# Expert results scattered by row, their area cleared earlier, and an embedding product cut into half tiles

### What does this kernel compute?

```python
def hier_moe(h, router_g, router_g_b, router_e, router_e_b, w_up, w_down):
    # h: (512, 2048). Top-1 of 4 groups, then top-2 of its 8 experts: 1024 (token, expert) pairs over 32 experts
    ...
    def expert_block(args):
        xb, e = args
        gate, up = jnp.split(xb @ w_up[e], 2, axis=-1)      # w_up[e]: 2048 x 1024
        return (jax.nn.silu(gate) * up) @ w_down[e]         # w_down[e]: 512 x 2048
    ...
    return jax.ops.segment_sum(y, tok_sorted, num_segments=T)

# in reference():
    x = x + hier_moe(...)
    gate = jax.nn.sigmoid(rms_norm(x) @ ple_gate[i])
    x = x + rms_norm((p[i] @ ple_proj[i]) * gate, ple_norm_g[i])   # p: 512 x 256, ple_proj: 256 x 2048
```

### What does the change do?

Three things change. (1) In the expert turns the 64 result rows are written by an indirect transfer issued by GpSimd, in pieces of half a row (4 KB) whose index per partition is computed once from the number of tokens of each expert; a slot that no token takes gets an index out of bounds, and the transfer leaves it out. (2) The area of those rows in DRAM (32 x 64 x 8 KB) is filled with zeros during the time mixing, by one transfer per turn of that stage. (3) `p @ ple_proj` is made in 32 tiles of 128x256, one in each expert turn from turn 2 on and three in the last one, and all 31 turns after the first are written out where a loop ran before for turns 1 to 14.

```diff
@@ time_mix @@
+        zeros = st.sb("zeros", [P, BANK])
...
+            cleared_rows = clear_rows.rearrange("(q r) (b n) -> q (r b) n", q=P, n=BANK)
+            PART = cleared_rows.shape[1] // PAIRS
             for g in range(PAIRS):
...
                 if g < PAIRS - 1:
                     load(g + 2, weights.COUNT, 6)
+                if g == 0:
+                    sp.wait_ge(sem["zeros_set"], 1)
+                sp.dma_start(cleared_rows[:, g * PART:(g + 1) * PART, :],
+                             zeros[:].unsqueeze(1).to_broadcast([P, PART, BANK])).then_inc(sem["cleared"], 16)
+            sp.wait_ge(sem["cleared"], 16 * PAIRS)
@@ experts @@
-    TILES = x_rows.shape[1] * CB
-    FIRST = E - TILES
+    HALF = BANK // 2
+    FIRST, PIECES = 2, 2 * x_rows.shape[1] * CB
+
+    def pieces(i):
+        first = i - FIRST
+        return range(first, first + 1) if i < E - 1 else range(first, PIECES)
...
+        def stored_before(i, extra):
+            return i * 32 - E * 16 if extra else i * 16
         def turns(eng, turn):
             turn(0, 0, 0, True)
-            with eng.Fori(1, FIRST - 1) as i:
-                turn(i, i, i * SLOTS, False)
-            for i in range(FIRST - 1, E):
+            for i in range(1, E):
                 turn(i, i, i * SLOTS, False)
@@ TensorE @@
             def embed(i):
-                c, t = divmod(i, NT)
+                c, n = divmod(i, 2 * NT)
+                t, half = divmod(n, 2)
...
+                if i > E - FIRST - 1:
+                    pe.wait_ge(sem["embed_kept"], i)
                 for k in range(loads.KP):
-                    ins = pe.matmul(ps[:, 0, :], loads.p_T[:, k, t * P:(t + 1) * P], loads.weights[:, c % 2, k, :],
+                    ins = pe.matmul(ps[:, 0, 0:HALF], loads.p_T[:, k, t * P:(t + 1) * P],
+                                    loads.weights[:, c % 2, k, half * HALF:(half + 1) * HALF],
                                     start=(k == 0), stop=(k == loads.KP - 1))
@@ ScalarE, end of a turn @@
                 if not first:
-                    act.wait_ge(sem["stored"], i * 32)
-                signal(act, act.activation(y[:, 1, :], ps[:, 5, :], ACT.Copy), sem["y_kept_s"], i + 1)
+                    act.wait_ge(sem["stored"], stored_before(i, extra))
+                ins = act.activation(y[:, 1, :], ps[:, 5, :], ACT.Copy)
+                if not extra:
+                    ins.then_inc(sem["y_kept_s"], 1)
+                    return
...
+        @block.gpsimd
+        def _(pool):
+            halves = y_dram.rearrange("s (c n) -> (s c) n", c=2)
+            pool.wait_ge(sem["rows_ready"], 1)
+            for i in range(E):
+                pool.wait_ge(sem["y_kept_v"], i + 1)
+                pool.wait_ge(sem["y_kept_s"], i + 1)
+                pool.indirect_dma_start(out=halves, out_offset=bass.IndirectOffsetOnAxis(ap=row_at[:, i:i + 1], axis=0),
+                                        in_=y[:].rearrange("p b n -> p (b n)"), in_offset=None,
+                                        bounds_check=halves.shape[0] - 1, oob_is_err=False
+                                        ).then_inc(sem["stored"], 16)
@@ VectorE, in turn 0 @@
+            def number_rows():
+                do = Chain(v, sem["row_steps"])
+                do(v.tensor_scalar(half[:], R["own_index"][:], SLOTS + 0.5, None, ALU.is_gt))
+                do(v.scalar_tensor_tensor(place[:], half[:], -float(SLOTS), R["own_index"][:], ALU.mult, ALU.add))
+                do(v.scalar_tensor_tensor(lead[:], place[:], 2.0, half[:], ALU.mult, ALU.add))
+                do(v.tensor_scalar(beyond[:], R["count"][:], place[:, 0:1], None, ALU.is_lt))
+                do(v.scalar_tensor_tensor(row_f[:], beyond[:], float(BEYOND), R["expert_row"][:], ALU.mult, ALU.add))
+                v.tensor_scalar(row_at[:], row_f[:], lead[:, 0:1], None, ALU.add).then_inc(sem["rows_ready"], 1)
```

More of the change, by code:

```diff
@@ L945, in ahead, with time_mix @@
                 sp.dma_start(self.params[:, n, :], a.rearrange("(g p) -> p g", p=P)).then_inc(self.par_in, 16)
-def time_mix(nc, C, norm_parts, weights, w2, a2, g2, mixed_T, width):
+def time_mix(nc, C, norm_parts, weights, w2, a2, g2, mixed_T, width, clear_rows):
     norm_h, norm_l = norm_parts
@@ L999, in time_mix @@
         state = st.sb("state", [P, NC, CHUNK])
+        zeros = st.sb("zeros", [P, BANK])
         ps = st.psum()
-        names = ("high", "low", "multiplied", "w2_in", "g2_in", "zeroed",
+        names = ("high", "low", "multiplied", "w2_in", "g2_in", "zeroed", "zeros_set", "cleared",
                  "lora_step", "lora_ready", "raw_ready", "shift_steps",
@@ L1368, in _ @@
             do.go(v.memset(state[:], 0.0))
+            v.memset(zeros[:], 0.0).then_inc(sem["zeros_set"], 1)
             do.go(v.memset(eps[:, 0:1], 1e-12))
@@ L1916, in route @@
         slot_f, over, order, take, slot_at = (R[n] for n in ("slot_f", "over", "order", "take", "slot_no"))
-        count = st.sb("count", [P, E])
+        count = R["count"]
         ones_row = st.sb("ones_row", [P, NB * E])
@@ L1959, in _ @@
             do.go(pool.iota(R["own_index"][:], [[0, 1]], base=1, channel_multiplier=1, **kw))
+            do.go(pool.iota(R["expert_row"][:], [[2 * SLOTS, E]], base=-2, channel_multiplier=0, **kw))
             do(pool.memset(ones_row[:], 1.0))
@@ L2038, in _ @@
             do.wait()
+BEYOND = 1 << 20
 class ExpertWeights:
@@ L2089, in experts @@
         y = st.sb("y", [P, 2, BANK])
+        half, place, lead = (st.sb(n, [P, 1]) for n in ("half", "place", "lead"))
+        beyond, row_f = st.sb("beyond", [P, E]), st.sb("row_f", [P, E])
+        row_at = st.sb("row_at", [P, E], I32)
         ps = st.psum()
         sem = {n: st.sem(n) for n in ("gain_in", "take_steps", "take", "gathered", "x_in", "x_turned", "items_ready",
-                                      "item_steps", "item_ready", "item_turned",
-                                      "x_scaled", "up_used", "up_done",
+                                      "item_steps", "item_ready", "item_turned", "rows_ready",
+                                      "x_scaled", "up_used", "up_done", "row_steps",
                                       "sigmoid", "gated", "hidden", "hid_turned", "hid_kept", "down_used",
@@ L2111, in turns @@
                         expert = eng.value_load(R["item_expert"][0:1, ds(i, 1)], min_val=0, max_val=E - 1)
-                        turn(i + E, expert, (i + E) * SLOTS, False)
+                        turn(i + E, expert, (i + E) * SLOTS, False, True)
                     eng.nop()
@@ L2121, in _, with turn @@
             loads.ahead(sp)
-            def turn(i, expert, row, first):
+            def turn(i, expert, row, first, extra=False):
                 if first:
                     return
-                if isinstance(i, int) and i > FIRST and (i - FIRST) % NT == 0 and (i - FIRST) // NT + 1 < CB:
+                if isinstance(i, int) and i > FIRST and (i - FIRST) % (2 * NT) == 0 and (i - FIRST) // NT // 2 + 1 < CB:
                     sp.wait_ge(sem["embedded"], i - FIRST)
-                    loads.load(sp, (i - FIRST) // NT + 1)
+                    loads.load(sp, (i - FIRST) // NT // 2 + 1)
                 for n in range(UP):
@@ L2159, in embed @@
             def embed(i):
-                c, t = divmod(i, NT)
-                if t == 0:
+                c, n = divmod(i, 2 * NT)
+                t, half = divmod(n, 2)
+                if n == 0:
                     pe.wait_ge(loads.weights_in[c % 2], 16 * (c // 2 + 1))
@@ L2175, in turn_x @@
                 if isinstance(i, int) and i > FIRST:
-                    pe.wait_ge(sem["embed_kept"], i - FIRST)
+                    pe.wait_ge(sem["embed_kept"], pieces(i - 1)[-1] + 1)
                 for b in range(2):
@@ L2204, in turn @@
                 if isinstance(i, int) and i >= FIRST:
-                    embed(i - FIRST)
+                    for piece in pieces(i):
+                        embed(piece)
                 gather(i + 1, 0)
@@ L2251, in turn @@
                 if isinstance(i, int) and i >= FIRST:
[L2252 to L2255, removed]
+                    for piece in pieces(i):
+                        n, half = divmod(piece, 2)
+                        c, t = divmod(n, NT)
+                        act.wait_ge(sem["embedded"], piece + 1)
+                        act.activation(emb[:, t, (2 * c + half) * HALF:(2 * c + half + 1) * HALF], ps[:, 0, 0:HALF],
+                                       ACT.Copy).then_inc(sem["embed_kept"], 1)
                 keep_gathered(i + 1)
@@ L2258, in turn @@
                 if not first:
-                    act.wait_ge(sem["stored"], i * 32)
-                signal(act, act.activation(y[:, 1, :], ps[:, 5, :], ACT.Copy), sem["y_kept_s"], i + 1)
+                    act.wait_ge(sem["stored"], stored_before(i, extra))
[3 more added lines that the diff above has]
+                    return
+                signal(act, ins, sem["y_kept_s"], i + 1)
```

(10 more changed lines are left out.)

### What does the profiler show before the change?

How to read it: one execution, slowest core, us unless ns; L and a number is a source line. 1 busy time by engine, 2 the same in 40 slices (tenths; PEclk the granted TensorE clock), 3 DMA queues, 4 the chain that set the end, 5 groups by cost and what they waited for, 6 DMA issues and landing times. The chain is left out here.

```text
span 2583.2 us, 39082 instructions
## 1 busy us (share of the span) xinstructions
PE 2393.6 (93%) x15752; PEld 1417.9 (55%) x15753; DVE 922.3 (36%) x1961; ACT 737.3 (29%) x1231; POOL 404.5 (16%) x501
## 2 busy tenths in 40 slices
PE   6989998999999999879959999999999999995997
PEld 5867776766776667657743333333333333332886
DVE  3234443444444443445452111111111111113776
ACT  4137775232232222255420000000000000001764
POOL 2022222634545444200000000000000000001000
PEclk9999999999999999879979999999999999997999
DMA  6322231211111110075559999999999999996655
GB/s 225 126 63 71 66 77 47 67 45 43 44 45 45 44 45 18 3 246 190 167 210 361 422 422 421 422 422 422 421 421 415 420 416 420 421 421 254 221 183 183
DMA packets 213745, 579.60 MB, mean 224 GB/s; under 512 B 31360, under 2 KB 120192, under 8 KB 161152
## 3 DMA queue, kind: packets, MB, share of 16 engines
q1 hardware_dynamic: 206752, 544.49, 55.4%
q0 software_dynamic: 1728, 16.25, 1.8%
q10 hardware_dynamic: 5120, 16.78, 1.6%
HBM read 546.56 MB, written 30.93 MB: 224 GB/s over the span
## 5 line engine op out<-in xcount | busy, mean ns | idle before, releaser
L2197 PE MATMUL moe_ps<-moe_w_up,moe_x_T 128*64 128x512 f32 x2048 | 448.2, 593 | 17.6 <-DMA moe_w_up<-in_w_up 16.8
L2197 PEld LDWEIGHTS moe_ps<-moe_w_up,moe_x_T 128*64 128x64 f32 x2048 | 145.5, 137 | 314.0 <-issue 276.2
L2145 PE MATMUL moe_ps<-x_rows,take 128*64 128x512 f32 x1056 | 242.4, 601 | 14.7 <-PEq L45 14.7
L2222 PE MATMUL moe_ps<-moe_w_down,moe_hid_T 128*64 128x512 f32 x1024 | 232.2, 595 | 0.0
L1061 PE MATMUL mix_ps<-norm_high,mix_w_high 128*128 128x512 f32 x384 | 179.7, 468 | 11.2 <-POOL mix_w_low L1567 9.8
L2422 POOL DMA_INDIRECT tail_y<-expert_rows,slot x8 | 8.1, 1009 | 1070.7 <-POOLq L45 1034.5
L2315 DVE TENSOR_TENSOR moe_hid<-moe_sig,moe_ps 128x256 f32<-128x256 f32 x32 | 13.5, 421 | 447.5 <-ACT moe_sig L2246 447.5
L2145 PEld LDWEIGHTS moe_ps<-x_rows,take 128*64 128x64 f32 x1056 | 72.2, 138 | 156.0 <-issue 156.0
L1061 PE MATMUL mix_ps<-norm_high,mix_w_low 128*128 128x512 f32 x384 | 152.2, 396 | 0.0
L1061 PE MATMUL mix_ps<-norm_low,mix_w_high 128*128 128x512 f32 x384 | 152.2, 396 | 0.0
L2222 PEld LDWEIGHTS moe_ps<-moe_w_down,moe_hid_T 128*64 128x64 f32 x1024 | 70.7, 137 | 131.7 <-issue 127.9
(11 more groups left out here) (390 smaller groups left out, 4268.4 us busy)
## 6 DMA issues: line engine op xcount, KB each, us to landing
moe_w_up<-in_w_up SPq DMA_DIRECT2D x128, 2048.0 KB, 23.4
moe_w_down<-in_w_down SPq DMA_DIRECT2D x64, 2048.0 KB, 19.9
out_weights<-in_w_out SPq DMA_DIRECT2D x64, 512.0 KB, 3.7
tail_weights<-in_ple_gate SPq DMA_DIRECT2D x64, 512.0 KB, 4.8
mix_w_rkv<-in_w_in SPq DMA_DIRECT2D x52, 512.0 KB, 3.9
attn_w_qk<-in_w_in SPq DMA_DIRECT2D x16, 1024.0 KB, 5.7
expert_rows<-moe_y ACTq DMA_DIRECT2D x64, 256.0 KB, 7.4
values_weights<-in_w_in SPq DMA_DIRECT2D x8, 1024.0 KB, 14.5
```

Of the source, the lines that this page charges most:

```text
L2145: ins = pe.matmul(ps[64 * c:64 * c + 64, 6 + b, :], take[:, t, :], x_rows[:, t, (2 * c + b) * BANK:(2 * c + b + 1) * BANK], start=(t == 0) ...
L2197: ins = pe.matmul(ps[64 * c:64 * c + 64, 2, :].rearrange("p (a f) -> p a f", a=2), x_T[:, k, :], cols[:, :, c, :], start=(k == 0), stop=(k ...
L2222: ins = pe.matmul(ps[64 * c:64 * c + 64, 4 + b, :], hid_T[:, f % 2, f // 2, :], w_d[:, n, s, (2 * c + b) * BANK:(2 * c + b + 1) * BANK], s ...
```

### What were the times without the change?

| what | value |
|---|---|
| median of 3 runs | 2582.13 us (2580.44 to 2585.01) |
| the profiled execution | 2585.37 us, span 2583.2 us |
| busy PE / DVE / ACT / POOL | 2393.6 / 922.3 / 737.3 / 404.5 us |
| HBM written, whole span | 30.93 MB |
| `expert_rows<-moe_y` transfers | 64 of 256 KB, 7.4 us from issue to landing |
| `moe_w_up`, `moe_w_down` transfers | 128 and 64 of 2048 KB |
| first and last gating product of the experts (L2316, 32 in all) | at 1377.5 and 2338.2 us |
| traffic in slices of 64.6 us, time mixing | 43 to 67 GB/s |
| traffic in such slices, experts | 415 to 422 GB/s |

### What happened to the run time?

The edit hardly moved the run time (-0.23%).

| | before | after |
|---|---|---|
| median of 20 runs each | 2585.11 us | 2578.45 us |
| ratio of after to before | | 0.9977, 95% interval 0.9971 to 0.9983 |
| the profiled execution | 2585.37 us | 2578.64 us |

The kernel became 6.7 us faster, where 12 us were forecast (2582 to 2570): the right direction and inside the forecast range, at about half the size. The forecast started from a median of 3 runs, 2582.13 us; the 20 runs of the same kernel have 2585.11.

The account below looks back on a forecast made before the run. The prediction took the expert stage to be bound almost equally by transfers saturated at 421 GB/s and TensorE at 95% busy. From 2582 us it took 16 us of gain and added 4 of cost: 2570 us, range 2558 to 2584.

Parts of the forecast that it names:

- The main cause: Expert stage: at most 1024 of 2048 result rows are taken, so 8.4 MB are not written, 0.26 MB a turn.
- The limit of a turn by transfers: Expert turns: transfers at 421 GB/s need 12.84 MB or 30.5 us, instead of 13.1 MB or 31.1 us.
- The early turns of the kernel before: Expert stage: transfers set early turns at 31.08 us; the new turn of about 30.6 gains 0.5 us over 15 turns.
- The spread embedding product: Expert turns: half a tile costs about 1 us, so TensorE needs 30.4 us; late turns gain 0.8 us over 16 turns.
- The waits left after the change: Expert stage: close limits interfering in some turns and loading ple_proj cut the gain from about 20 us to 16.
- the two limits meeting: Expert turns: transfers at 30.5 us and TensorE at 30.4 us get in each other's way in some turns.
- The clearing: Time mixing: writing 16.8 MB of zeros where transfers move only some 50 GB/s costs 0 to 2 us.
- the rival by which the clears hold up the weight loads there: Time mixing: 2 MB clears ahead in SyncE's queue hold each turn some 3 us; total 2601 us; slower had chance 0.10.
- its other half: Expert stage: indirect writes cost transfers as much time as whole ones, so only about 5 us is gained, from spread embedding.
- The end of the stage: Last expert turn and tail: about 1 us for two further half tiles, about 2 us for the last scatter before fetching.

### Why was the prediction right in direction and too large?

**The main cause, right.** The result rows of untaken slots are no longer written: 0.26 MB less in each turn of an expert stage whose transfers are saturated at 421 GB/s. That is the gain; in the change as it was made, nothing else adds to it. In profiles of one execution each, the time from the first to the last expert's sigmoid is 960.7 us before and 952.5 us after; with the same indirect transfer but the untaken rows written too it is 963.2 us, and that kernel took 1.0022 of the time before (interval 1.0010 to 1.0034) against 0.9977 for the change. Skipping the rows is worth 963.2 - 952.5 = 10.7 us of that stretch. In what follows the stretch is called the expert stretch, and turn n is its part from the sigmoid of expert n-1 to that of expert n, the first expert being 0.

**The limit of a turn by transfers, right.** The forecast was 12.84 MB or 30.5 us a turn instead of 31.1. With all rows written 17 of the 21 turns from 11 on take 31.0 to 31.3 us, and with the untaken ones left out most take 30.5.

**The early turns of the kernel before, wrong; this is the step that failed.** The prediction took one early turn of 31.08 us, with its wait of 1.57 us for weights, for all of turns 1 to 15, and counted 0.5 us of gain in each. The product it had read was the first that waited after the lead of the transfers was gone. Turns 2 to 6 took 29.3 us, without that wait, because the first expert's weights are in the core when the stage begins and the transfers fall behind only by 1.8 us a turn: from issue to landing the `w_up` transfers took 14.8 us in the second turn of the stage and 24.7 to 25.8 us from the eighth on. By 31.08 and 31.36 us the 31 turns would be 15 x 31.08 + 16 x 31.36 = 968.0 us; they were 960.7. These 7.3 us are nearly the whole difference between the 16 us taken for the expert stage and the 8.2 us measured. In these five turns the change costs time: they now take 30.5 us, 1.2 us more each (four by a half tile, the first by the turning of `p`, which the change moves there). In all, the forecast was 16 us of gain and 4 of cost, and the two profiled executions differ by 8.2 us of gain and 1.9 of cost.

**The spread embedding product, wrong.** It was to even out the turns and so to give 0.8 us in the late ones. As it was made it brought nothing. With the indirect transfer kept and the product put back as whole tiles in the turns of experts 16 to 31, the expert stretch was 952.2 us, the same as the 952.5 with half tiles. The half tiles with direct stores made the kernel slower, 1.0015 of the time before (1.0007 to 1.0024). The turn lengths of the two kernels with the indirect transfer say where it went. Against whole tiles, the half tiles win 7.2 us in turns 17 to 31 (463.9 us against 471.1) and 0.9 us in turns 9 to 16, and lose 8.4 us in turns 2 to 8 (213.5 against 205.1), where TensorE was the limit and had neither a tile to make nor `p` to turn. They also cost more in all: a half tile adds 30.50 - 29.30 = 1.20 us to a turn and a whole one 31.35 - 29.29 = 2.06, so 32 halves are 38.4 us of TensorE where 16 wholes are 33.0; the prediction had said about 1 us. And 15 late turns at 30.5 instead of 31.35 us would have won 12.8 us rather than 7.2; the next point tells what took most of the rest.

**The waits left after the change, right in sum by luck.** The prediction put the turn at 30.6 us, 948.6 us in all, and took off 4 us of gain for the two limits meeting and for loading `ple_proj`; the stretch was 952.5 us, 3.9 more. The 4 us were a guess that fitted; the prediction did not see where the waits come from. SyncE waits for the last half tile of a slice of `ple_proj` before it loads the next slice, and holds back the four `w_up` reloads of that turn behind it. At the end of turn 9 that left the transfers idle for the worth of 6.5 us; in turn 18 TensorE then waited 2.6 us and ran its next 16 matmuls in 5.14 us instead of 3.65, at a granted clock that began at 0.50. With only the slice load moved behind the four reloads the turn took 30.5 us instead of 34.8, the stretch 947.8 us, and the kernel 0.9951 of the time before (0.9939 to 0.9964). So this order of issue costs the changed kernel 4.7 us of the stretch, beside the 8.2 that it gained. Without it the half tiles may be worth something after all, 947.8 us against the 952.2 of whole tiles, but the whole tiles have a slice wait of their own (32.1 us in turn 24) and were not tried with the load moved, so this is not shown. The kernel before has the same order of issue and its longest turns, 32.45 and 32.64 us, behind two of its slices.

**The clearing, right.** 0 to 2 us were allowed for 16.8 MB of zeros. Both kernels reach the first expert's sigmoid at 1376.6 us, with 67 GB/s instead of 38 in the time mixing, and the kernel with half tiles and direct stores, which clears nothing, reaches it at 1376.7. So the rival by which the clears hold up the weight loads there, by some 3 us in each of 8 turns, falls. So does its other half, that the indirect writes cost as much as whole rows: writing the untaken rows too made the stretch 10.7 us longer.

**The end of the stage, right in sum and not in its terms.** 3 us were allowed: 1 for the extra half tiles and 2 for the last scatter. From the last sigmoid to the tail's first fetch the profiles read 24.3 us before and 27.3 after. With whole tiles and the indirect transfer it is 24.9 us, and with half tiles and direct stores 26.6. So the three half tiles of the last turn, each waiting for the copy of the one before, cost 2.3 us and the scatter 0.6. At the end of the span 1.9 us are left. The time behind the first fetch read from 217 to 223 us in the six profiles, and the cause of that stays open; so the expert stretch tells more of what a part of the change is worth than whole times do.

### What carries over to other kernels?

Where transfers start a stage with a lead, read the turn lengths from the first turn to the last: one turn from the middle shows the steady state, and an early turn with the lead still there has the other limit. Before work is spread over turns to balance them, check that the turns that get it have room, and that cutting it in pieces does not make it dearer. A wait put into the queue that feeds the limiting transfers holds back all that stands behind it, so a small load that depends on late work belongs behind the large ones.

### What did the runs show of the hardware?

- An indirect write whose indices are out of bounds moved no bytes for them: 8.12 MB instead of 16.25 in 31 transfers of the expert stage, though the profile counts 4464 packets in both. The profile's total of HBM bytes written reads 47.71 MB with the untaken rows left out and with all rows written, so it does not show the saving; the queue's bytes and the turn length do.
- A turn held by TensorE grew by 1.20 us for a 128x256 float32 tile of two 128-deep products and by 2.06 us for a 128x512 one: half the columns cost 58% of the time.
- Behind a wait of TensorE of 2.6 us the granted clock read 0.50 over 2.5 us and 0.84 over the next 2.5, and the 16 matmuls there took 1.5 us longer.
